# A hybrid decoder layer on eight cores: the next tile's conv blocks are issued inside the current tile's second SSD chunk

## The chip, the cores and the metric

One Trainium2 chip, all eight cores. Each core computes one of the eight prompt sequences (2048 tokens) and 16 of the 128 single-token samples, with the same weights and without traffic between cores. The time is that of the slowest core, in microseconds of device time. TensorE, VectorE, ScalarE, GpSimd and the DMA queues run their own instruction streams in order and meet through semaphores.

## The reference, cut to what matters

One layer of a Mamba-2 style decoder, then a convolutional FFN:

```python
hn = rmsnorm(x, norm1_w)
proj = hn @ w_in                     # z 1536 | xBC 2048 | dt 24 | v 512
xbc, conv_new = causal_dwconv(xbc, conv_buf, conv_w, conv_b)   # width 4
xbc = jax.nn.silu(xbc)               # x: 24 heads x 64, B and C: 4 groups x 64
dt = jax.nn.softplus(dt_raw + dt_bias)
y_ssd, h_new = ssd_scan(xs, dt, a, bm, cm, h0)                 # chunks of 128
y_ssd = rmsnorm((y_ssd + d_skip * xs) * jax.nn.silu(z), ssd_norm_w)   # in 4 groups
y_pool, pool_new = pool_mixer(v, pool_buf, pos0, pool_w, pool_scale)
x = x + jnp.concatenate([y_ssd, y_pool], axis=-1) @ w_out
hn = rmsnorm(x, norm2_w)
u, ffn_new = causal_dwconv(hn @ w_up, ffn_buf, ffn_conv_w, ffn_conv_b)  # width 3
gate, val = jnp.split(u, 2, axis=-1)
x = x + (jax.nn.silu(gate) * val) @ w_down
```

In `ssd_scan` a chunk's output for a head is (C B^T, weighted by exp of differences of a cumulative sum) times x, plus the contribution of the state that enters the chunk. The exponentials are taken anew for each head and chunk; the state goes from chunk to chunk. The results are the final rows of both requests and all new states.

## The kernel before, in words

The program has two phases with a barrier between them. The first does the 16 sample rows, and then the prompt in 8 tiles of 256 tokens (`T1`), each with two chunks of 128. The second does the FFN in 4 tiles of 512 tokens. Every operation is recorded by a small planner (`Prog`, lines 34 to 183) in the order in which the Python code is written. It appends each to its engine's list and adds semaphore waits from the named tiles read and written. There is no scheduler: the order of the code is the order of each engine's queue. PSUM is one tensor of eight banks (`ps`, banks 0 to 7), and a bank is one name, so whoever writes it waits for all who read it.

A prompt tile `ti` goes through these steps:

- `stage_BCD`: dt projections, softplus (Exp and Ln on ScalarE), `stage_D_front`, the conv stage `stage_C`, `stage_D_back`.
- `stage_D_front`: the four v blocks are projected and copied to `V`. Ten window sums on GpSimd are put into the list `D_pool`; one is taken out for each conv block and the rest in `stage_D_back`, where VectorE makes `mT16` of them and TensorE applies the pooling weights.
- `stage_C`: 16 blocks of 128 channels of xBC. For a block: 8 matmuls of 256 columns into one of the banks 3, 4, 7; a copy to `Rst` and a scaled copy in place (Identity, called the affine below) on ScalarE; three SCALAR_TENSOR_TENSOR passes on VectorE for the taps (line 473); one block later silu on ScalarE into `xsT`; two blocks later two float32 transposes into bank 5 or 6 and a copy to `x_tok` on ScalarE (even blocks) or VectorE (odd). Blocks 0 to 11 are x, 12 and 13 B, 14 and 15 C.
- `ssd_chunk(ti, 0)` and `ssd_chunk(ti, 1)`: z is projected into banks 0 to 2 and goes through silu into `zsil`. Then come six batches of four heads. `batch_front(k)` has 12 decay matmuls into bank 6 or 7, four Exp on ScalarE into `Eh` and four products on VectorE into `Mh`; `batch_back(k)` has the eight output matmuls of the batch. VectorE then multiplies by `zsil` into `ybuf` (line 669), ScalarE and VectorE norm it, TensorE transposes it and the state is updated. In the first chunk the next tile's input is normed and transposed into the other `hnT` (`pre_heads` and `gap`); in the second the first chunk's output projection is made in the `gap`.

In the FFN, `ffn_norm_front` loads and norms four row blocks of 128, `ffn_norm_back` transposes them through banks 6 and 7 (eight transposes for a row block, and a VectorE product for each bank), `ffn_up` makes 22 pairs of blocks, and `ffn_down` sums 22 matmuls into bank 6 and 22 into bank 7 for each row block. It is written after the norm front and before the norm back of the next tile.

Helper lines that the rows name: L187 a matmul, L191 a transpose, L195 an activation, L199 a tensor-tensor product or sum, L209 a scalar-tensor-tensor pass, L213 a copy, L653 and L655 the output matmuls.

## Time and profile before

| | us |
| --- | --- |
| runs shown: median of 3 (lowest, highest) | 1984.73 (1971.91, 1985.81) |
| profiled execution, its own time | 1972.61 |
| its span, slowest core | 1970.7 (cores 1958.3 to 1970.7) |
| TensorE matmuls busy in the span | 1313.0 (67%) |
| VectorE busy | 961.6 (49%) |
| ScalarE busy | 950.3 (48%) |
| GpSimd busy | 329.2 (17%) |
| prompt tiles of the first phase, about | 276 to 1240 |

Shares of the whole span are means over stages with different limits: the sample rows are limited by transfers, the prompt tiles by nothing in particular, and the FFN's up stage by TensorE. In the prompt tiles, 964 us, TensorE is busy 691, ScalarE 526, VectorE 485 and GpSimd 166 us. A tile takes about 124 us. A timeline row reads: start in us, length in us, engine, line, operation, tiles, shapes and count; in brackets the idle time before it and who ended it. A row with a count above one holds several instructions in a row.

### The profile page before, as it was taken

How to read it: one execution, taken by the hardware profiler on the slowest of the kernel's cores; microseconds unless marked ns; L12 is line 12 of the kernel's file. 1: busy time of each engine (PE TensorE's matmuls, PEld its weight loads, DVE VectorE, ACT ScalarE, POOL GpSimd, SP SyncE). 2: the span in 40 equal slices, each digit the busy share in tenths (PEclk: the TensorE clock that was granted, in tenths of full speed). 3: DMA queues.
4: the chain of work that ended last, by engine and by line, in shares of the span. 5: the costliest groups of instructions: out<-in, count | busy, mean ns of one | idle time of the engine just before them, and what ended most of it. 6: DMA issues, size and time to landing. Idle time of an engine off the chain costs nothing. (4 is left out here: it accounts for less than half of the span.)

```text
span 1970.7 us, 31729 instructions; the slowest of 8 cores (1958.3 to 1970.7 us)
## 1 busy us (share of the span) xinstructions
PE 1313.0 (67%) x8249; PEld 748.3 (38%) x8249; DVE 961.6 (49%) x1984; ACT 950.3 (48%) x2077; POOL 329.2 (17%) x877
## 2 busy tenths in 40 slices
PE   0220265867768677586776867289689888997763
PEld 0110043545545445454554544143244343443331
DVE  0028364354543555435464364069269379287120
ACT  0110165474554745547455464268358468376122
POOL 1217120120201202012020120231011011011000
PEclk9955677987968879798797988679799999998775
DMA  7945110100101001010010100399410200200110
GB/s 111 135 105 183 55 46 1 65 1 2 65 1 65 1 1 65 1 65 1 1 65 1 44 1 1 86 172 163 113 54 1 97 33 13 97 1 6 63 44 8
DMA packets 48449, 100.36 MB, mean 51 GB/s; under 512 B 7840, under 2 KB 20672, under 8 KB 48161
## 3 DMA queue, kind: packets, MB, share of 16 engines
q0 software_dynamic: 20832, 30.07, 10.6%
q1 hardware_dynamic: 25617, 60.89, 9.5%
q10 hardware_dynamic: 1824, 7.37, 1.0%
q8 instruction: 71, 1.16, 0.2%
q14 instruction: 105, 0.86, 0.1%
HBM read 103.90 MB, written 25.56 MB: 66 GB/s over the span
## 5 line engine op out<-in xcount | busy, mean ns | idle before, releaser
L187 PE MATMUL ps<-hn2T,w_up_sb 128*128 128x512 bf16 (+1 forms) x1760 | 329.2, 340 | 12.2 <-DVE hn2T L199 7.7
L209 DVE SCALAR_TENSOR_TENSOR ps<-RR,vecB,ps 128x512 f32<-128x512 f32 x352 | 257.6, 752 | 43.3 <-ACT ps L195 23.1
L209 DVE SCALAR_TENSOR_TENSOR ps<-Rst,vecA,ps 128x256 f32<-128x256 f32 x384 | 183.7, 487 | 94.4 <-ACT ps L195 59.5
L187 PEld LDWEIGHTS ps<-hn2T,w_up_sb 128*128 128x128 bf16 x1760 | 142.2, 99 | 198.7 <-issue 53.0
L187 PE MATMUL ps<-w_dn_sb,actT 128*128 128x512 bf16 (+1 forms) x748 | 176.0, 399 | 35.5 <-DMA w_dn_sb<-w_down 18.1
L195 ACT ACT_TABLE_LOAD x63 | 80.8, 1283 | 193.4 <-PE ps L187 80.4
L187 PE MATMUL ps<-hnT,WA 128*128 128x256 bf16 x1280 | 168.5, 282 | 6.6 <-ACT V L195 6.6
L195 ACT ACTIVATE ps<-ps,vecB 128x512 f32<-128x512 f32 x176 | 132.6, 753 | 16.4
L199 DVE TENSOR_TENSOR Mh<-Eh,CBsb 128x128 bf16<-128x128 bf16 x384 | 86.6, 225 | 109.4 <-ACT Eh L195 92.5
L195 ACT ACTIVATE RR<-ps 128x512 f32<-128x512 f32 x176 | 105.2, 598 | 70.6 <-PE ps L187 47.7
L187 PEld LDWEIGHTS ps<-hnT,WA 128*128 128x128 bf16 x1280 | 129.1, 102 | 25.8 <-issue 8.4
L195 ACT ACTIVATE Eh<-ps,sm 128x128 bf16<-128x128 f32 x384 | 107.9, 376 | 45.5 <-PE ps L655 43.1
L187 PEld LDWEIGHTS ps<-w_dn_sb,actT 128*128 128x128 bf16 (+1 forms) x748 | 74.8, 101 | 135.9 <-issue 57.4
L187 PE MATMUL ps<-WA,hnT 128*128 128x512 bf16 (+1 forms) x512 | 122.3, 403 | 0.8 <-DVE hnT L199 0.8
L187 PE MATMUL ps<-WA,ycatT 128*128 128x512 bf16 x512 | 116.4, 387 | 5.3 <-DVE cdecH L213 3.5
L199 POOL TENSOR_TENSOR H<-H,cdecH 128x768 f32<-128x768 f32 x16 | 23.5, 1471 | 449.4 <-DVE cdecH L213 449.4
L191 PE MATMUL ps<-ident,xin 128*128 128x128 f32 (+1 forms) x200 | 42.3, 378 | 82.5 <-ACT xin L195 36.9
L187 PE MATMUL ps<-tri,dtA 128*128 128x128 bf16 x768 | 91.0, 249 | 9.0 <-ACT Eh L195 7.7
L191 PE MATMUL ps<-ident,xsT 128*128 128x128 f32 x224 | 48.9, 303 | 71.3 <-ACT xsT L195 48.7
L199 DVE TENSOR_TENSOR ag<-ps,ag 128x512 f32<-128x512 f32 (+1 forms) x34 | 23.4, 691 | 129.1 <-PE ps L187 72.7
L187 PE MATMUL ps<-negtri,identb 128*128 128x128 bf16 x384 | 85.3, 250 | 0.0
L653 PE MATMUL ps<-x_tok,Mh 128*128 128x64 bf16 x384 | 63.1, 207 | 31.7 <-DVE Mh L199 26.4
(211 smaller groups left out, 2067.4 us busy)
## 6 DMA issues: line engine op xcount, KB each, us to landing
w_up_sb<-w_up POOLq DMA_DIRECT2D x10, 1024.0 KB, 45.6
xin<-x_p SPq DMA_DIRECT2D x16, 512.0 KB
xres<-x_p SPq DMA_DIRECT2D x16, 512.0 KB
x2s<-xres SPq DMA_DIRECT2D x16, 512.0 KB
ag<-x2s SPq DMA_DIRECT2D x32, 256.0 KB
y_p<-ag SPq DMA_DIRECT2D x32, 256.0 KB
Hb<-st_ssm SPq DMA_DIRECT2D x12, 512.0 KB
ssm_s<-Hb ACTq DMA_DIRECT2D x12, 512.0 KB, 3.0
```

What stands on the lines that cost most here:

```text
L187: return lambda e: e.matmul(out, lhsT, rhs, start=start, stop=stop)
L191: return lambda e: e.transpose(out, in_, ident)
L195: return lambda e: e.activation(out, in_, func, **kw)
L199: return lambda e: e.tensor_tensor(out, a, b, op)
L209: return lambda e: e.scalar_tensor_tensor(out, in0, scalar, in1, op0, op1)
L653: p.group("pe", [lambda e, yo=yo, h=h, col=col: e.matmul(yo, Mh[h % NB][:], x_tok[:, j, col:col + 64], start=False, stop=False, skip_group ...
```

## The change

The last argument of the second chunk, `hidden`, is a generator that issues the first 12 conv blocks (x) of the next tile. The scan calls it between its batches: two blocks after each output batch 0 to 4, three steps (two blocks and the drain) after batch 5. The conv stage proper then has only blocks 12 to 15 in tiles 1 to 7 and all 16 in tile 0. In the second chunk the blocks use banks 3 and 4 for the projection and bank 5 for the transposes. `x_tok` exists twice. To make room `xsT` has three buffers for four, `zsil` and `junkB` are bfloat16, and the window sums share scratch tiles. In the FFN the transposes go through banks 0 to 3, and the last matmul of each down group is an operation of its own, so that the first 21 no longer wait for the last product.

```diff
-            stage_C(ti, hT, HN)
+            for _ in stage_C_gen(ti, hT, HN, cs, (3, 4, 7), (5, 6)):
+                pass
             stage_D_back(ti)
 
-        def stage_C(ti, hnT, HN):
+        def stage_C_gen(ti, hnT, HN, cs, CB3, TB):
             pend_silu = []
             pend_tr = []
-            CB3 = (3, 4, 7)
-            for c in range(16):
-                b = CB3[c % 3]
+            xtk = x_tok[ti % 2]
+            xtkey = f"x_tok{ti % 2}"
+            for idx, c in enumerate(cs):
+                b = CB3[idx % len(CB3)]
...
-                        X = xsT[c % 4]
-                        xk = f"xsT{c % 4}"
+                        X = xsT[c % 3]
+                        xk = f"xsT{c % 3}"
...
-                            tb = 5 + (c % 2)
+                            tb = TB[c % len(TB)]
...
                 if len(pend_tr) > 1:
                     pend_tr.pop(0)()
+                yield
             while pend_silu:
                 pend_silu.pop(0)()
             while pend_tr:
                 pend_tr.pop(0)()
+            yield
...
+            def hid(n):
+                if hidden is not None:
+                    for _ in range(n):
+                        next(hidden, None)
             batch_back(0)
+            hid(2)
             for k in range(2, 6):
                 batch_front(k)
                 batch_back(k - 1)
+                hid(2)
             batch_back(5)
+            hid(3)
...
-            zsil = sbp("zsil", [128, SSDW])
+            zsil = sbp("zsil", [128, SSDW], BF16)
...
-                stage_BCD(ti)
+                stage_BCD(ti, list(range(16)) if ti == 0 else list(range(12, 16)))
...
-                ssd_chunk(ti, 1, gap=lambda ti=ti: do_out(ti, 0, (6, 7)))
+                hidden = None
+                if nxt:
+                    hidden = stage_C_gen(ti + 1, hnT[(ti + 1) % 2], [f"hnT{(ti + 1) % 2}_0", f"hnT{(ti + 1) % 2}_1"],
+                                         list(range(12)), (3, 4), (5,))
+                ssd_chunk(ti, 1, gap=lambda ti=ti: do_out(ti, 0, (6, 7)), hidden=hidden)
...
-        def ffn_norm_back(ntok, banks=(6, 7)):
+        def ffn_norm_back(ntok, banks=(0, 1, 2, 3)):
...
-                    b = banks[half]
+                    b = banks[(j % 2) * 2 + half]
...
-                                      start=(fc == 0), stop=(fc == 21)) for fc in range(22)],
-                            reads=AK + WDN, writes=pk(b))
+                                      start=(fc == 0), stop=False) for fc in range(21)],
+                            reads=AK[0:21] + WDN[0:21], writes=pk(b))
+                    p.op("pe", MM(ps[0:nr, b, :], actT[:, 21, j * 128:j * 128 + nr], w_dn_sb[:, 21, hh * 512:(hh + 1) * 512],
+                                  start=False, stop=True), reads=AK[21:] + WDN[21:], writes=pk(b))
```

The order of ScalarE's queue in the second chunk of tile 0, from the silu of z on. `Eh` are the scan's exponentials, `Rst` and `ps` a conv block's copy and affine, `xsT` its silu:

```order
 L195 ACTIVATE zsil<-ps 128x1536
-L195 ACTIVATE Eh<-ps,sm 128x128 x24
+L195 ACTIVATE Eh<-ps,sm 128x128 x8
+L195 ACTIVATE Rst<-ps 128x256
+L195 ACTIVATE ps<-ps,vecA 128x256
+L195 ACTIVATE Rst<-ps 128x256
+L195 ACTIVATE ps<-ps,vecA 128x256
+L195 ACTIVATE xsT<-ps 128x256
+L195 ACTIVATE Eh<-ps,sm 128x128 x4
```

The 24 exponentials, one run before, now stand in five runs with silu of conv blocks between them.

TensorE's queue at the same place, after the change, from the end of output batch 1. The `hnT,WA` rows are the projections of two blocks, the `xsT` rows their transposes, and the `tri,dtA` row begins the next batch of decay matmuls:

```order
L660 MATMUL ps<-x_tok,Mh 128x64
L662 MATMUL ps<-x_tok,Dmat 128x64
L187 MATMUL ps<-hnT,WA 128x256 x8
L191 MATMUL ps<-ident,xsT 128x128 x2
L187 MATMUL ps<-hnT,WA 128x256 x8
L191 MATMUL ps<-ident,xsT 128x128 x2
L187 MATMUL ps<-tri,dtA 128x128 x2
```

Before, the `tri,dtA` row of the next batch followed the output matmuls directly.

GpSimd's queue after the change, at the end of the conv stage of tile 1. `SRES` and `SSCR` are the window sums, and the `Rst` and `halo` rows belong to conv block 15:

```order
L213 COPY Rst<-halo 128x3
L213 COPY halo<-Rst 128x3
L199 TENSOR_TENSOR SSCR<-V 128x270
L199 TENSOR_TENSOR SSCR<-SSCR 128x268
L199 TENSOR_TENSOR SRES<-SSCR 128x264
L199 TENSOR_TENSOR SSCR<-V 128x270
L199 TENSOR_TENSOR SSCR<-SSCR 128x268
L199 TENSOR_TENSOR SSCR<-SSCR 128x264
L199 TENSOR_TENSOR SRES<-SSCR 128x256
```

Before, a pair of `Rst` and `halo` copies stood between any two sums; now seven sums stand in a row at the end.

## Rows read from the trace of the kernel before

**Rows 1.** Busy time by stretches: conv stage and head, second chunk's scan twice.

```profile
core 5: us, PE busy (x) PEld busy (x) DVE busy (x) ACT busy (x) POOL busy (x), PEclk, DMA share, GB/s
510.00:549.60 39.60, 23.23 (x173) 17.23 (x170) 27.39 (x65) 26.20 (x63) 12.19 (x43) 0.88 0.11 38
...
601.03:613.54 12.51, 9.30 (x99) 7.49 (x99) 5.41 (x24) 8.06 (x25) 0.00 (x0) 0.73 0.01 2
...
478.03:489.61 11.58, 8.84 (x99) 6.69 (x99) 5.41 (x24) 8.06 (x25) 0.00 (x0) 0.85 0.01 2
```

**Rows 2.** Timeline of ScalarE in the conv stage, columns as told above.

```profile
515.10 1.28 ACT L195 ACT_TABLE_LOAD   x1 [0.94 <-DVE ps L209]
...
516.68 0.38 ACT L195 ACTIVATE Rst<-ps 128x256 f32<-128x256 f32 x1
517.15 0.54 ACT L195 ACTIVATE ps<-ps,vecA 128x256 f32<-128x256 f32 x1
517.62 0.38 ACT L195 ACTIVATE xsT<-ps 128x256 f32<-128x256 f32 x1
517.88 0.38 ACT L195 ACTIVATE x_tok<-ps 128x256 bf16<-128x256 f32 x1
...
520.90 0.39 ACT L195 ACTIVATE Rst<-ps 128x256 f32<-128x256 f32 x1
...
540.28 0.39 ACT L195 ACTIVATE Rst<-ps 128x256 f32<-128x256 f32 x1
```

**Rows 3.** Timeline of ScalarE in the second chunk's scan and norm.

```profile
601.03 1.28 ACT L195 ACT_TABLE_LOAD   x1
...
605.43 1.15 ACT L195 ACTIVATE Eh<-ps,sm 128x128 bf16<-128x128 f32 x4 [0.92 <-PE ps L655]
...
617.91 1.12 ACT L195 ACTIVATE ybuf<-ybuf,ssq 128x384 f32<-128x384 f32 x2
```

**Rows 4.** Timeline of VectorE in the conv stage and the second chunk.

```profile
513.34 3.26 DVE L209 SCALAR_TENSOR_TENSOR ps<-Rst,vecA,ps 128x256 f32<-128x256 f32 x6 [6.06 <-ACT ps L195]
...
522.15 0.42 DVE L213 CAST x_tok<-ps 128x256 bf16<-128x256 f32 x1
...
546.01 0.42 DVE L209 SCALAR_TENSOR_TENSOR mT<-SB,V 128x256 bf16<-128x256 f32 x1
...
607.68 1.00 DVE L199 TENSOR_TENSOR Mh<-Eh,CBsb 128x128 bf16<-128x128 bf16 x4 [0.31 <-ACT Eh L195]
...
613.54 1.76 DVE L199 TENSOR_TENSOR ybuf<-ps,zsil 128x1536 f32<-128x1536 f32 x1 [0.47 <-PE ps L655]
```

**Rows 5.** Timeline of GpSimd in the conv stage, one window sum.

```profile
523.66 0.62 POOL L199 TENSOR_TENSOR SA<-SB 128x264 f32<-128x264 f32 x1
```

**Rows 6.** The page's costliest groups: the table loads, busy and mean ns.

```profile
L195 ACT ACT_TABLE_LOAD x63 | 80.8, 1283 | 193.4 <-PE ps L187 80.4
```

**Rows 7.** Timeline of TensorE: transposes, projection, decay matmuls twice, transposes of ybuf.

```profile
522.98 0.41 PE L191 MATMUL ps<-ident,xsT 128*128 128x128 f32 x2 [0.78 <-DVE ps L209]
523.23 1.04 PE L187 MATMUL ps<-hnT,WA 128*128 128x256 bf16 x8
...
604.39 0.27 PE L187 MATMUL ps<-tri,dtA 128*128 128x128 bf16 x2 [0.22 <-ACT Eh L195]
...
605.00 0.22 PE L187 MATMUL ps<-negtri,identb 128*128 128x128 bf16 x1
...
608.11 0.37 PE L187 MATMUL ps<-tri,dtA 128*128 128x128 bf16 x2 [0.32 <-ACT Eh L195]
...
609.23 0.31 PE L187 MATMUL ps<-negtri,identb 128*128 128x128 bf16 x1
...
620.57 1.47 PE L191 MATMUL ps<-ident,ybuf 128*128 128x128 f32 x12
```

**Rows 8.** Timeline of TensorE between two FFN tiles.

```profile
1582.18 1.94 PE L191 MATMUL ps<-ident,xin 128*128 128x128 f32 x8 [3.57 <-DVE hn2T L199]
```

**Rows 9.** Timeline of VectorE at the end of an FFN up stage.

```profile
1533.60 1.28 DVE L199 TENSOR_TENSOR actT<-ag,ps 128x512 bf16<-128x512 f32 x2
```

More of the change, by code:

```diff
@@ L493, in post @@
                                 if c % 2 == 0:
[L494 to L498 removed]
+                                    p.op("act", ACT(xtk[:, :, c * 128:(c + 1) * 128], src, AF.Copy),
+                                         reads=pk(tb), writes=[xtkey])
+                                else:
+                                    p.op("dve", CP(xtk[:, :, c * 128:(c + 1) * 128], src),
+                                         reads=pk(tb), writes=[xtkey])
                             else:
@@ L536, in stage_D_front @@
                 ck = f"V{g}"
-                bufs = [(SAB[g][0], f"SA{g}"), (SAB[g][1], f"SB{g}")]
+                nsteps = g + 1
                 step = 1
-                bi = 0
                 lo = 0
-                while step < w:
-                    nb, nk = bufs[bi % 2]
-                    bi += 1
+                for si in range(nsteps):
+                    if si == nsteps - 1:
+                        nb, nk = SRES[g], f"SRES{g}"
+                    else:
+                        nb, nk = SSCR[si % 2], f"SSCR{si % 2}"
                     lo2 = lo + step
@@ L574, in stage_D_back, with ssd_chunk @@
                                 scale=pscale[:, g:g + 1]), reads=pk(b) + ["vecA"], writes=["ycatT_p"])
-        def ssd_chunk(ti, j, pre_heads=None, gap=None, defer_out=False):
+        def ssd_chunk(ti, j, pre_heads=None, gap=None, defer_out=False, hidden=None):
             hT = hnT[ti % 2]
+            xtk = x_tok[ti % 2]
+            xtkey = f"x_tok{ti % 2}"
             tok0 = ti * T1 + j * 128
@@ L602, in ssd_chunk @@
             p.op("dve", TT(w2, tmp, dtj, ALU.mult), reads=["dte", f"dt_tok{j}"], writes=["w2"])
-            xt3 = x_tok[:, j, :].rearrange("p (h d) -> p h d", h=H)
+            xt3 = xtk[:, j, :].rearrange("p (h d) -> p h d", h=H)
             def b3(v):
@@ L626, in ssd_chunk @@
             p.op("pool", TT(xw[:].rearrange("p (h d) -> p h d", h=H), xt3, b3(w2), ALU.mult),
-                 reads=["x_tok", "w2"], writes=["xw"])
+                 reads=[xtkey, "w2"], writes=["xw"])
             NB = 8
@@ L652, in batch_back @@
                     lastb = (h % 8 == 7)
-                    p.group("pe", [lambda e, yo=yo, h=h, col=col: e.matmul(yo, Mh[h % NB][:], x_tok[:, j, col:col + 64],
+                    p.group("pe", [lambda e, yo=yo, h=h, col=col: e.matmul(yo, Mh[h % NB][:], xtk[:, j, col:col + 64],
                                                                               start=False, stop=False, skip_group_check=True),
-                                   lambda e, yo=yo, h=h, col=col, lastb=lastb: e.matmul(yo, Dmat[:, h, :], x_tok[:, j, col:col + 64],
+                                   lambda e, yo=yo, h=h, col=col, lastb=lastb: e.matmul(yo, Dmat[:, h, :], xtk[:, j, col:col + 64],
                                                                                          start=False, stop=lastb, skip_group_check=True)],
-                            reads=[f"Mh{h % NB}", "x_tok", "Dmat"], writes=pk(col // 512))
+                            reads=[f"Mh{h % NB}", xtkey, "Dmat"], writes=pk(col // 512))
             batch_front(0)
@@ L951, in build_nc @@
             Rst = [sbp(f"Rst{i}", [128, 3 + T1]) for i in range(2)]
-            xsT = [sbp(f"xsT{i}", [128, T1]) for i in range(4)]
+            xsT = [sbp(f"xsT{i}", [128, T1]) for i in range(3)]
             halo = sbp("halo", [128, 16, 3])
-            x_tok = sbp("x_tok", [128, 2, SSDW], BF16)
+            x_tok = [sbp(f"x_tok{i}", [128, 2, SSDW], BF16) for i in range(2)]
             BT16 = sbp("BT16", [128, 2, T1], BF16)
@@ L958, in build_nc @@
             V = sbp("V", [128, 4, 15 + T1])
-            SAB = [[sbp(f"SA{g}", [128, 15 + T1]), sbp(f"SB{g}", [128, 15 + T1])] if g > 0 else
-                   [sbp("SA0", [128, 15 + T1]), None] for g in range(4)]
+            SRES = [sbp(f"SRES{g}", [128, 15 + T1]) for g in range(4)]
+            SSCR = [sbp(f"SSCR{i}", [128, 15 + T1]) for i in range(2)]
             D_fin = []
```

16 lines of the change are left out of this document (6 added, 10 removed).

## The prediction, made before the changed kernel ran

> **What bounds the kernel now.** I read the page first, then the busy time by stretches of one 256-token tile, then the timelines of ScalarE, TensorE and VectorE inside that tile. No engine is full over the span, so what a change is worth must be read from the stretch it touches. Two stretches matter. In the conv stage of a tile (half of the first window of [rows 1]) TensorE is granted 0.88 of its 2.4 GHz and VectorE, with three scalar-tensor-tensor passes for each block, sets the pace: blocks follow one another at about 1.75 us, from block 3's copy at 520.90 to block 15's at 540.28 [rows 2]. In the scan of the second chunk, from the table load at 601.03 to the gating multiply at 613.54 [rows 3, 4], nobody is full: in 12.51 us VectorE works 5.41, ScalarE 8.06, TensorE 9.30 [rows 1]. The same stretch of the tile before takes 11.58 us [rows 1]; I take 12.0 for it. It is a chain: TensorE's decay matmuls, four exponentials on ScalarE, four products on VectorE, back to TensorE.
>
> **Term 1, what leaves the conv stage.** In tiles 1 to 7 only blocks 12 to 15 stay there. Block 15's copy then comes where block 3's comes now: 540.28 - 520.90 = 19.4 us earlier [rows 2]. What follows block 15 (its three passes, the last casts, the pool means) is unchanged, if the pooling sums on GpSimd keep up. Four of the ten sums go with the four blocks, six are left behind them: 6 x 0.62 us [rows 5] after about 522.2 (block 15's copy 520.90 and 0.38, a halo copy of about 0.2 and one sum) is 525.9. The last of the mT products on VectorE starts at 546.01 now [rows 4], 5.7 us after block 15's copy, so at 526.6 then. The sums stay hidden, by 0.7 us. Gain: 7 x 19.4 = 136 us.
>
> **Term 2, what the scan stretch becomes.** Twelve blocks are put between the batches of exponentials, two after each batch of output matmuls. ScalarE's queue for one round reads: 4 exponentials, copy and affine of block c, silu of block c-1, copy of x_tok, copy and affine of c+1, silu of c. Exponential and silu alternate. In the trace every such alternation has its own ACT_TABLE_LOAD of 1283 ns (63 of them [rows 6]), and the load begins only when the wait of its instruction has ended: at 515.10, after 0.94 us of idleness [rows 2], and silu starts after it. So a load is added in full to a chain, not hidden in a wait. Counted along the new order: five switches to silu and five back, 10 new loads a tile, 70 in all, 70 x 1.283 = 90 us of ScalarE.
>
> The round, from the start of its first load, at full TensorE clock:
> load 1.28, four exponentials 4 x 0.28 (from 1.15 for four [rows 3], overlapped), copy 0.47, affine 0.47 (516.68, 517.15, 517.62 [rows 2]), load 1.28, silu 0.3: 5.0 us. Now comes a new wait. The projection of c+1 goes to one of only two banks, 3 and 4, and that bank is freed by the silu of c-1, which has just run. So TensorE starts the eight matmuls now: 0.14 and 1.04 us [rows 7]. x_tok's copy (0.26) lies inside this. Then copy, affine, silu: 1.25 us. Sum about 7.6 us. TensorE's own path (projection, transpose 0.41, then the 12 decay matmuls, 604.39 to 605.22, 0.83 us [rows 7]) is ready for the next round at about the same moment. VectorE has 2 x 1.6 + 4 x 0.23 + 0.4 = 4.5 us of work in a round and waits [rows 4].
> With TensorE at its lower level, 1.2 GHz, the decay matmuls take 608.11 to 609.54 = 1.43 us [rows 7], 1.7 times as long. Projection, transpose and decay then add 0.8 + 0.3 + 0.6, and the round is 9.2 us.
> The stretch: a first part until silu of block 0 is done (load 1.28, 8 exponentials overlapped with the output matmuls to 4.2, projection 1.04, two copies and affines, the passes 1.6, load, silu) 8.7 us; four rounds; and a last part without exponentials (projection 1.1, copy and affine 1.0, silu 0.3, projection 1.2, copy and affine 1.0, passes 1.7, silu 0.4, transpose 0.5, copy 0.5) about 8.0 us.
> Full clock: 8.7 + 4 x 7.6 + 8.0 = 47.1 us. Half clock: 9.7 + 4 x 9.2 + 9.5 = 56.0 us.
> The clock granted in this stretch now is 0.73 and 0.85 [rows 1], between the two levels, with TensorE busy three quarters of it. I take a value nearer to full: rounds of 8.2, ends of 9.2 and 8.4, together 50.4 us. Against 12.0: 38.4 us more a tile, 7 tiles: 269 us.
> The tenth load falls before the Ln that ends the chunk. ScalarE's normalised halves are out at 617.91 + 1.12 = 619.03 and the transposes that need them start at 620.57 [rows 3, 7], because TensorE is in the deferred output projection. 1.28 us fits in these 1.5, so it costs 0; without the cover it would be 7 x 1.28 = 9 us.
>
> **Weighing a page.** After each load the next activation starts at once: the load at 515.10 ends at 516.38 and the copy of block 2 behind the silu starts at 516.68 [rows 2]. The Trainium skill, ScalarE: Activation LUTs, section What ACT_TABLE_LOAD costs, gives the same 1283 ns for the load but adds a drain of about 1380 ns to each switch; no room for that is left between those rows. By the page's figure the sum would be another 70 x 1.38 = 97 us worse (an estimate from the page).
>
> **Term 3, the FFN.** The transposes of the normalised rows use four banks in place of two. Now the second row block's start only at 1582.18, when VectorE has emptied a bank at the end of its queue, and take 1.94 us [rows 8]; with four banks they are done by then, so 2.0 us fall away in 3 of the boundaries (the fourth has one small block): 6 us. The last matmul of each down group alone waits for the last product: the two products take 1.28 us in a row [rows 9] and the first matmul waited for the second, so 0.65 us in 3 tiles; the first tile's down stage waits for weights. 2 us. Together -8 us.
>
> **Other edits at nothing.** zsil in bfloat16: the gating multiply takes 1.76 us with a 1536-wide PSUM input [rows 4], and this input stays float32; bounds 0 and half of that in 16 calls (-14 us), I take 0. Three xsT buffers for four: a buffer is rewritten three blocks later, after its transpose; 0. Buffers of x_tok, SRES and SSCR: the ScalarE, VectorE and GpSimd work is the same; 0.
>
> **Sum.** -136 + 269 - 8 = +125 us, against the profiled execution's own 1972.6 us: 2097.6, so about 2098. That execution lies 12 us below the median of the runs shown and near their lowest; I take its side and let the range hold the rest.
>
> **Rivals.**
> 1. TensorE's clock decides within the same mechanism. Full clock everywhere: 7 x (47.1 - 12.0 - 19.4) - 8 = +102, 2075 us; half clock: 7 x (56.0 - 31.4) - 8 = +164, 2137 us. For full: projections add TensorE work. Against: TensorE has some 4 us of work in a round of 8. Forecast with this spread: chance 0.70.
> 2. The queues overlap better than I wrote and ScalarE's own work sets the stretch: 10 loads 12.8, 24 exponentials 6.7, twelve times 1.22 for copy, affine and silu 14.6, six x_tok copies 1.6: 35.7, with the end 37. Then 7 x (37 - 31.4) - 8 = +31: 2004 us. Against: the two banks. Chance 0.14 for coming out between 1993 and 2045.
> 3. Faster. VectorE sets the stretch, as it sets the conv stage now, because the loads are fewer than I count or fall into waits: 12 x 1.6 + 6 x 0.4 + 24 x 0.23 = 27 us, with the end 28. 7 x (28 - 31.4) - 8 = -32: 1941 us. The point that decides is a stretch of 31.4 + 8/7 = 32.5 us, that is rounds of less than 3.9 us in place of 7.6. The room is real: VectorE works 5.41 us of 12.51 [rows 1]. Against it: ScalarE's own 35.7 us is past the point before any wait is counted, and only fewer than seven of the ten loads would bring it below. Chance 0.07; 0.04 that it ends within 1%. The Trainium skill, Perfetto Trace Analysis, section Optimization Strategy, speaks for this rival: it says that stages with different most-contended engines may gain from being interleaved.
> 4. Worse than half clock: the loads carry more than they show, or the longer stretch leaves TensorE at the lower clock also in the z and output projections that follow: 4 x 7 us of those a tile at 1.3 times their length would be 8 us a tile, 56 in all, so above 2150. Chance 0.05.
>
> **Chances.** About 1% is what a measurement of this kernel can tell from no change. Slower by over 1%: 0.70 + 0.14 + 0.05 = 0.89. Within: 0.04. Faster: 0.07. The range for 8 in 10 takes in the spread of the clock and the upper half of rival 2: 2020 to 2160.
>
> **What would show it.** Table loads 133 in place of 63. The exponentials' groups of four in the second chunk of tiles 0 to 6 some 8 us apart, each group and each first silu of a round behind a load. The stretch from the load behind zsil to the gating multiply 47 to 56 us in those tiles and about 12 in tile 7. The wait of the second Rst copy of a round on TensorE, about 1 us. The conv stage shorter by 19 us. VectorE's and ScalarE's busy work otherwise unchanged. It is wrong if the loads are fewer, if the round is near 4 us, or if the pooling sums show up as a wait before mT.

## The result and the profile after

| | before | after |
| --- | --- | --- |
| median of 10 runs each, us (lowest, highest) | 1983.76 (1971.91, 2058.86) | 2118.82 (2113.03, 2186.74) |
| ratio of times, 95% interval | | 1.0708 (1.0681 to 1.0734) |
| profiled execution, us | 1972.61 | 2113.03 |
| granted TensorE clock, mean of a core | 0.826 to 0.833 | 0.793 to 0.801 |
| table loads on ScalarE | 63 | 133 |

In some executions the cores of one die have a lower clock and take longer (the highest times); the ratio leaves them out. The change makes the kernel 7.1% slower. The profiled execution is 140 us longer; +125 was forecast. The page of the kernel after (columns: busy us and mean ns of one, then the idle time before the group and who ended most of it):

```profile
PE 1339.5 (63%) x8249; PEld 771.8 (37%) x8249; DVE 971.0 (46%) x1984; ACT 1037.8 (49%) x2147; POOL 332.0 (16%) x877
...
L209 DVE SCALAR_TENSOR_TENSOR ps<-Rst,vecA,ps 128x256 f32<-128x256 f32 x384 | 185.7, 488 | 220.8 <-ACT ps L195 192.9
...
L187 PE MATMUL ps<-hnT,WA 128*128 128x256 bf16 x1280 | 195.5, 312 | 130.4 <-ACT xsT L195 123.8
...
L195 ACT ACT_TABLE_LOAD x133 | 170.6, 1283 | 207.0 <-PE ps L187 88.0
```

and the conv projections on the page of the kernel before:

```profile
L187 PE MATMUL ps<-hnT,WA 128*128 128x256 bf16 x1280 | 168.5, 282 | 6.6 <-ACT V L195 6.6
```

ScalarE is busy 87 us longer; the 70 additional loads are 90 of that [rows 6]. The conv projections waited 6.6 us in all before and now wait 130 us, nearly all of it for a silu of `xsT`. One of their matmuls takes 312 ns on the mean, at a lower granted clock, and took 282 before.

Tile by tile, each time from the named operation's start: the conv stage (from dt to the pool result) went from 41.1 to 43.4 us in tiles 1 to 7 down to 20.9 to 21.7, 21.1 us less on the mean. From `zsil` in the second chunk to the gating multiply, 12.2 to 14.0 us became 54.9 to 56.6 in tiles 0 to 6 and stayed 13.0 in tile 7; the mean loss is 42.2. From the gating multiply to the next tile's dt it takes 0.6 us more. The first chunk is as before. That is 7 x (42.2 - 21.1 + 0.6) = +152 us. Some 10 come back behind the prompt tiles: 3 between the last tile and the first up matmul, 4 in the up and down stages, 3 in the tail.

The busy time of the kernel after, in the columns of [rows 1]: one round of tile 2, then the scan stretch of tile 3, from the load behind `zsil` to the gating multiply, in its six parts (first part, four rounds, last part). The stretch is 53.62 us here and within 0.1 of that in tiles 0, 4, 5 and 6.

```profile
core 0: us, PE busy (x) PEld busy (x) DVE busy (x) ACT busy (x) POOL busy (x), PEclk, DMA share, GB/s
...
653.61:662.45 8.84, 5.95 (x38) 4.64 (x39) 2.86 (x8) 6.41 (x14) 0.75 (x4) 0.50 0.01 2
...
791.68:800.50 8.82, 4.33 (x47) 3.20 (x47) 4.64 (x14) 6.95 (x17) 0.69 (x4) 1.00 0.00 0
800.50:809.34 8.84, 4.91 (x38) 4.15 (x39) 2.86 (x8) 6.41 (x14) 0.75 (x4) 0.63 0.00 0
809.34:818.18 8.84, 5.36 (x45) 4.25 (x43) 4.16 (x11) 6.41 (x14) 0.75 (x4) 0.69 0.01 3
818.18:826.99 8.81, 5.82 (x48) 4.62 (x46) 4.16 (x11) 6.39 (x14) 0.75 (x4) 0.71 0.00 0
826.99:834.68 7.69, 2.92 (x34) 2.17 (x29) 3.88 (x11) 6.40 (x13) 0.75 (x4) 1.00 0.00 0
834.68:845.30 10.62, 5.61 (x26) 3.39 (x27) 5.23 (x13) 3.49 (x9) 0.56 (x3) 0.61 0.00 1
```

ScalarE in the round of tile 2, from its first load to the first load of the next:

```profile
653.61 1.28 ACT L195 ACT_TABLE_LOAD   x1
654.91 1.14 ACT L195 ACTIVATE Eh<-ps,sm 128x128 bf16<-128x128 f32 x4
655.92 0.40 ACT L195 ACTIVATE Rst<-ps 128x256 f32<-128x256 f32 x1
656.42 0.54 ACT L195 ACTIVATE ps<-ps,vecA 128x256 f32<-128x256 f32 x1
656.97 1.28 ACT L195 ACT_TABLE_LOAD   x1
658.27 0.38 ACT L195 ACTIVATE xsT<-ps 128x256 f32<-128x256 f32 x1
658.55 0.38 ACT L195 ACTIVATE x_tok<-ps 128x256 bf16<-128x256 f32 x1
660.81 0.39 ACT L195 ACTIVATE Rst<-ps 128x256 f32<-128x256 f32 x1 [1.89 <-PE ps L187]
661.29 0.54 ACT L195 ACTIVATE ps<-ps,vecA 128x256 f32<-128x256 f32 x1
661.76 0.38 ACT L195 ACTIVATE xsT<-ps 128x256 f32<-128x256 f32 x1
662.45 1.28 ACT L195 ACT_TABLE_LOAD   x1 [0.32 <-PE ps L187]
```

and TensorE's two projections of this round, then those of the first round of tile 3:

```profile
653.74 1.86 PE L187 MATMUL ps<-hnT,WA 128*128 128x256 bf16 x8 [3.09 <-ACT xsT L195]
...
658.80 1.87 PE L187 MATMUL ps<-hnT,WA 128*128 128x256 bf16 x8 [2.77 <-ACT xsT L195]
...
800.63 1.03 PE L187 MATMUL ps<-hnT,WA 128*128 128x256 bf16 x8 [3.09 <-ACT xsT L195]
...
805.68 1.87 PE L187 MATMUL ps<-hnT,WA 128*128 128x256 bf16 x8 [3.81 <-ACT xsT L195]
```

Three things are to be seen. Two loads stand in the round, and nothing idles in front of them; ahead of the load that opens the next round it is 0.32 us. The second `Rst` waits 1.89 us for a projection, and that projection starts at 658.80, directly after the silu at 658.27 that frees its bank. And it takes 1.87 us, where it took 1.04 before [rows 7]. In tile 2 TensorE has its lower level, 0.50, through the whole round. In tile 3 the mean is 0.63, and yet the round is the same 8.84 us: the first projection runs in 1.03 us, hidden under load and exponentials, and the second, which ScalarE waits for, in 1.87. The mean clock of these rounds does not tell their length; the level at the one projection that is waited for does. The one round at 1.00 (826.99) took 7.69 us; no load follows it, so the 0.32 us ahead of one is not in it. Of the 8.84 us 2.57 are loads and 2.21 waits.

### The profile page after: what moved, and what is told of

It reads as the page before. It is cut to its first block and busy times, and to the rows that moved or that the text cites. A ratio compares the mean times of both kernels' runs of the same rounds, so it can differ in the third digit from the quotient of the medians.

```text
span 2111.5 us, 31248 instructions; the slowest of 8 cores (2088.2 to 2111.5 us)
## 1 busy us (share of the span) xinstructions
PE 1339.5 (63%) x8249; PEld 771.8 (37%) x8249; DVE 971.0 (46%) x1984; ACT 1037.8 (49%) x2147; POOL 332.0 (16%) x877
## 5 line engine op out<-in xcount | busy, mean ns | idle before, releaser
L187 PE MATMUL ps<-hnT,WA 128*128 128x256 bf16 x1280 | 195.5, 312 | 130.4 <-ACT xsT L195 123.8
L187 PEld LDWEIGHTS ps<-hnT,WA 128*128 128x128 bf16 x1280 | 134.4, 110 | 168.5 <-issue 141.2
L187 PE MATMUL ps<-WA,ycatT 128*128 128x512 bf16 x512 | 124.7, 406 | 3.7 <-DVE cdecH L213 3.4
L187 PE MATMUL ps<-WA,hnT 128*128 128x512 bf16 (+1 forms) x512 | 119.2, 396 | 0.8 <-DVE hnT L199 0.8
L187 PE MATMUL ps<-tri,dtA 128*128 128x128 bf16 x768 | 98.3, 260 | 5.5 <-ACT Eh L195 4.2
L191 PE MATMUL ps<-ident,xsT 128*128 128x128 f32 x224 | 57.8, 350 | 66.4 <-ACT xsT L195 48.2
L213 POOL COPY halo<-Rst 128x3 f32<-128x3 f32 x128 | 24.0, 188 | 453.9 <-ACT Rst L195 451.2
L195 ACT ACTIVATE Rst<-ps 128x256 f32<-128x256 f32 x128 | 49.4, 386 | 86.5 <-PE ps L187 83.9
L187 PE MATMUL ps<-negtri,identb 128*128 128x128 bf16 x384 | 91.0, 260 | 0.0
L195 ACT ACTIVATE junk<-ag 128x512 bf16<-128x512 f32 (+1 forms) x34 | 21.4, 629 | 127.6 <-DVE ag L199 127.2
```

The source lines that it names most:

```text
L187: return lambda e: e.matmul(out, lhsT, rhs, start=start, stop=stop)
L191: return lambda e: e.transpose(out, in_, ident)
L195: return lambda e: e.activation(out, in_, func, **kw)
L213: return lambda e: e.tensor_copy(out, in_)
```

## The experiments

Two theories stood against each other for where the 42 us a tile go: the table loads (with whatever they carry), and the two-bank wait made long by the low clock. A third was that other edits of the change matter. What a kernel is said to take less or more than the change is the difference of the medians (2118.82 for the change); of two values, one is the difference of the lowest times.

### The interleaving switched off, all else kept

```diff
-                stage_BCD(ti, list(range(16)) if ti == 0 else list(range(12, 16)))
+                stage_BCD(ti, list(range(16)))
...
-                if nxt:
+                if False:
                     hidden = stage_C_gen(ti + 1, ...
```

> The change with its main part undone: all 16 conv blocks stay in the conv stage of every tile, and nothing is put into the scan; the FFN edits, the smaller buffers and the bfloat16 tiles stay. If the interleave is the whole loss (my theory), the time falls back to the kernel before, less 3 us for the FFN (the four FFN tiles took 593.2 us before and 590.0 in the changed kernel): 1965 to 1972 in a fast profiled run, ratio 0.995 to 1.000. Rival, the other edits cost part of the loss (shared sum buffers, three xsT buffers, a slower start of the FFN tiles): above 1985, ratio over 1.005.

Measured: 1974.09 us (lowest 1964.63), 0.9985 (0.9968 to 1.0002) of before's 1976.11 in the same comparison; 63 loads, and every stage as before. The whole loss belongs to the interleaving. The FFN edits are in this kernel too. From the first up matmul to the last instruction its slowest core takes 677.2 us, and 676.5 before; on the mean of the eight cores it is 673.6 for 676.4. What the edits do at their own places is told with the FFN term below.

### The hidden blocks' silu as a copy: no alternation of tables

```diff
-                        p.op("act", ACT(X[:], accp, AF.Silu), reads=pk(b), writes=[xk])
+                        p.op("act", ACT(X[:], accp, fn), reads=pk(b), writes=[xk])
...
-                                         list(range(12)), (3, 4), (5,))
+                                         list(range(12)), (3, 4), (5,), fn=AF.Copy)
```

> The interleaved blocks use Copy in place of Silu (their x values then miss the silu; nothing else differs), so the ten table loads of a tile go and every other instruction and wait stays. If each load lies in full on ScalarE's chain, a round loses 2 x 1.28 us, 8.84 to 6.3, and the time falls by 7 x (9 x 1.28) = 81 us, to about 2038; the projection's wait on its bank may give some back, so 2030 to 2060. Rival, the loads lie in waits for TensorE and the two-bank chain sets the round: less than 25 us gained, above 2090. Rival, each switch costs 2.66 us as the page has it: 168 us gained, about 1950.

The x values of tiles 1 to 7 lack their silu here, so this kernel serves for its time only. Measured: 2021.59 us (lowest 2012.29), 1.0221 (1.0152 to 1.0290) of before: 97 us less than the change, with 63 loads, and more than the 81 expected. ScalarE's batches of exponentials in tile 3, and the second `Rst` of the round between them:

```profile
757.37 1.14 ACT L195 ACTIVATE Eh<-ps,sm 128x128 bf16<-128x128 f32 x4
...
761.46 0.38 ACT L195 ACTIVATE Rst<-ps 128x256 f32<-128x256 f32 x1 [1.05 <-PE ps L187]
...
762.67 1.14 ACT L195 ACTIVATE Eh<-ps,sm 128x128 bf16<-128x128 f32 x4
```

and its window there, with one of TensorE's projections behind it:

```profile
755.00:770.00 15.00, 10.37 (x118) 8.41 (x119) 10.61 (x31) 10.38 (x32) 2.08 (x11) 1.00 0.01 2
```

```profile
757.63 1.03 PE L187 MATMUL ps<-hnT,WA 128*128 128x256 bf16 x8 [0.49 <-ACT xsT L195]
```

The round is 5.3 us for 8.84. Without the loads TensorE is granted its full clock here (1.00), and the projection is back at 1.03 us. Of the 3.5 us, 2.57 are the two loads, and 0.84 are the second `Rst`'s wait, 1.05 us for 1.89. So taking out 70 loads is worth 97 to 101 us, 1.4 us each. The nine a tile that stand on the chain are 81 of these; most of the rest comes with the clock, through that wait. But the kernel is still 2.2% slower than before with no additional load at all.

### A third bank for the hidden projections

The even decay batches give up bank 7 from batch 2 on.

```diff
-                ab = 6 + (k % 2)
+                ab = 6 + (k % 2) if (hidden is None or k < 2) else 6
...
-                                         list(range(12)), (3, 4), (5,))
+                                         list(range(12)), (3, 4, 7), (5,))
```

> The interleaved blocks rotate over three banks (3, 4, 7), and the decay matmuls of batches 2 to 5 in the second chunk all use bank 6. Silu and the ten loads stay. If the projection's wait for the silu of the block before last is the second half of the round (1.89 us on the second Rst copy), the round falls from 8.84 to about 6.9, set by ScalarE 6.3 to 6.6 or by TensorE at 1.2 GHz 7.0: with the drain some 10 us a tile, 70 us in all, 2113 to 2040 or 2050. Rival, the loads alone set the pace: less than 20 us.

Measured: 2064.19 us (lowest 2059.26), 1.0444 (1.0414 to 1.0474) of before, 54 us less than the change, where some 70 were expected; from `zsil` to the gating multiply it takes 48.3 us for 54.9 to 56.6, the round 7.48. ScalarE in a round of this kernel:

```profile
779.79 0.39 ACT L195 ACTIVATE Rst<-ps 128x256 f32<-128x256 f32 x1
...
782.07 1.28 ACT L195 ACT_TABLE_LOAD   x1 [0.95 <-PE ps L187]
```

and TensorE ahead of that load:

```profile
780.05 0.66 PE L191 MATMUL ps<-ident,xsT 128*128 128x128 f32 x2 [4.05 <-ACT x_tok L195]
780.50 0.42 PE L187 MATMUL ps<-tri,dtA 128*128 128x128 bf16 x2
```

The wait of the second `Rst` is gone, as it had to be if the bank was its cause. Six tenths of a microsecond came back in another place: the exponentials wait 0.95 us for the decay matmuls, for 0.32. These start right behind a block's transposes, which waited 4.05 us for the copy of `x_tok` that frees bank 5, the only transpose bank of the hidden blocks. So the queue ahead of the decay matmuls holds them here, and not their own bank.

### TensorE kept busy with unread matmuls

Six 512-column matmuls whose result nobody reads stand ahead of each round's second projection, in a bank that the next decay batch overwrites.

```diff
                     for i in range(n):
+                        if i == 1 and k < 5:
+                            db = 6 + ((k + 1) % 2)
+                            p.group("pe", [MM(ps[:, db, :], identb[:], y1b[:, 0:512]) for _ in range(6)],
+                                    reads=["identb", "y1b"], writes=pk(db))
                         next(hidden, None)
```

> Six extra matmuls of 512 columns, whose result nobody reads, stand before the second projection of each round, where TensorE waits 2.8 to 3.1 us. All loads, banks and waits stay. If TensorE's lower clock (0.50 granted in a round) comes from its idleness there, the granted clock rises toward 1.0, the projection falls from 1.86 to 1.04 us and the decay batch from 1.43 to 0.83: the round from 8.84 to about 7.6, which is 7 x 7 = 50 us less, about 2065. Rival, the clock stays at 0.50 and the extra 2.6 us fit into the wait: no change, 2105 to 2125. Rival, they do not fit: slower by up to 20 us.

Measured: 2111.79 us (lowest 2110.22), 1.0694 (1.0660 to 1.0727) of before. About 2065 was expected, and hardly anything of the total came back, though the rounds did get shorter: from load to load, three of them in tile 3 take 8.58, 7.69 and 7.70 us for 8.84, 8.84 and 8.81. The window of the rounds in one tile, and of the last part behind them:

```profile
800.00:824.00 24.00, 14.82 (x131) 11.03 (x132) 12.53 (x34) 19.20 (x39) 2.23 (x12) 0.93 0.00 1
824.00:841.00 17.00, 8.92 (x43) 5.82 (x45) 6.87 (x17) 7.18 (x16) 1.30 (x7) 0.58 0.00 0
```

```profile
813.67 1.03 PE L187 MATMUL ps<-hnT,WA 128*128 128x256 bf16 x8 [0.49 <-ACT xsT L195]
```

Where the unread matmuls stand the clock is 0.93 and the projection takes 1.03 us. In the last part, which has none, it is 0.58, and the time from the last batch to the gating multiply rose from 17.0 to 18.4 us; the part ahead of the rounds grew by 0.3. So the same was done with unread matmuls in the last part as well (2, 3 and 8 of them):

```diff
-                        if i == 1 and k < 5:
+                        if i == 1 or k == 9:
...
+                                           for _ in range((2, 3, 8)[i] if k == 9 else 6)],
```

> The extra matmuls of the run before in every round, and also in the drain (2, 3 and 8 of them before the last two projections and the last transposes), where the clock had fallen to 0.58. All loads, banks and waits of the change stay. Full-clock working of the prediction: rounds of 7.6, ends of 8.7 and 8.0, the stretch 47.1 us against 53.5, so 7 x 6.4 = 45 us less: about 2070. Rival, the extra matmuls delay the real ones in the drain as much as the clock gives back: 2095 to 2115 as in the run before.

Measured: 2086.56 us (lowest 2084.48), 1.0539 (1.0460 to 1.0618) of before. The stretch of tile 3:

```profile
777.70:827.80 50.10, 32.32 (x259) 22.11 (x265) 24.95 (x67) 36.05 (x76) 4.21 (x23) 0.95 0.00 1
```

At 0.95 of the clock the stretch still takes 50.1 us, where the change has 53.6 at a mean of 0.76. Holding the clock in this way gives back 28 to 32 us in all, where 45 were expected: some 26 in the seven stretches, and 6 behind them, where the way from the gating multiply to the next tile's dt takes 17.1 us in most tiles for 17.9. The unread matmuls take TensorE's time too, so this is what is left after their own cost.

### Blocks in groups of four

Hidden blocks after output batches 1, 3 and 5 only, so that fewer switches are needed.

```diff
             batch_back(0)
-            hid(2)
...
-                hid(2)
+                if k % 2 == 0:
+                    hid(4)
             batch_back(5)
-            hid(3)
+            hid(5)
```

> The same twelve interleaved blocks with their silu, two banks, but in groups of four: after the output matmuls of batches 1, 3 and 5 in place of two after each of batches 0 to 4. ScalarE then switches 6 times more than in the kernel before in place of 10 (105 loads in the trace in place of 133). If a load costs its 1.28 us in full on the chain and the block work is unchanged, 4 x 1.28 = 5.1 us a tile and 36 in all come back: about 2080. As taking all ten out gave 92 to 100 us, 9 to 10 us for a load over the seven tiles, the same by proportion is 37 to 40 us. Rival, the position of the blocks and not the number of loads matters: within 10 us of 2115, or slower, as the scan waits for four blocks in a row.

Measured: 2152.89 us (lowest 2151.07), 1.0910 (1.0796 to 1.1025) of before. The expected value missed, in sign; the rival that was named, slower because four blocks stand in a row, is what came. The page has the fewer loads, and the time has not:

```profile
L195 ACT ACT_TABLE_LOAD x105 | 134.7, 1283 | 201.4 <-PE ps L187 85.2
```

ScalarE inside a group:

```profile
829.65 0.38 ACT L195 ACTIVATE Rst<-ps 128x256 f32<-128x256 f32 x1 [1.89 <-PE ps L187]
...
833.12 0.38 ACT L195 ACTIVATE Rst<-ps 128x256 f32<-128x256 f32 x1 [2.16 <-PE ps L187]
...
836.60 0.38 ACT L195 ACTIVATE Rst<-ps 128x256 f32<-128x256 f32 x1 [1.89 <-PE ps L187]
```

Blocks follow one another here every 3.47 us (829.65, 833.12, 836.60), twice the 1.75 of the conv stage [rows 2]: silu, then the projection at half clock, then copy, affine, silu, one after the other. In the change one of a round's two projections runs while ScalarE loads and takes exponentials (653.74 beside 653.61). Grouping took 28 loads out and put the projections that lay under them on the chain. The loads and the bank wait cover each other in part, so their prices must not be added.

### No load and no bank wait: silu later, three banks

The third pass of a hidden block writes `xsT`, `x_tok` is kept raw, and one silu over all of it follows in the next tile's conv stage.

```diff
+                    lt = late and k == 2
+                    p.op("dve", STT(xsT[c % 3][:] if lt else accp, R[:, k:k + T1], cw(k, c), accp, ALU.mult, ALU.add),
...
+                        if not late:
                             p.op("act", ACT(X[:], accp, AF.Silu), reads=pk(b), writes=[xk])
...
+            if ti > 0:
+                p.op("act", ACT(x_tok[ti % 2][:], x_tok[ti % 2][:], AF.Silu), reads=[f"x_tok{ti % 2}"],
+                     writes=[f"x_tok{ti % 2}"])
```

> Two blocks after each batch as in the change, three banks, and no silu among the exponentials: the third pass on VectorE writes xsT, x_tok is filled without silu, and one silu over the whole x_tok is made in the conv stage of the next tile, where ScalarE waits some 3 us for the pooling. No load is added (63), and the work of ScalarE in a round is 3.3 us. If with loads and bank wait gone VectorE sets the round (2 x 1.6 + 4 x 0.23 + 0.4 = 4.5 us), the stretch is 33 to 35 us and the tile as long as before, since the conv stage gives back 21: 1965 to 1985. Rival, TensorE's in-order queue keeps the round at the 5.3 us of the run without silu: stretch 38 and 1995 to 2010. Rival, the scan absorbs the blocks into its idle time: below 1950.

Measured: 2005.77 us (lowest and profiled 1988.94), before 2000.48 in this comparison; ratio 1.0066 (0.9997 to 1.0134), 63 loads. 1965 to 1985 was expected, so this missed too. One stretch:

```profile
735.80:770.90 35.10, 21.38 (x219) 17.03 (x222) 22.80 (x66) 20.94 (x56) 4.21 (x23) 0.90 0.01 1
```

35.1 us is a little past the 32.5 that the prediction had as the break-even, and the time is a little above before's or equal to it. VectorE is busy 22.8 of the 35.1, ScalarE 20.9: rounds of 3.7 to 5.6 us and then 14.8 for the last part. With both named causes removed, the idea at best breaks even over the whole kernel. In the prompt tiles themselves, from the first dt to the last gating multiply, it loses: 987 us on the mean of the eight cores, for 961 before; the FFN, which has its edits here too, is 10 us shorter. In the last part the hidden blocks still share one transpose bank (waits of 2.1 and 3.1 us ahead of their transposes); no run separates that.

### The same, spread over a longer stretch

Of the 12 blocks two go before the z projection, eight into the scan (1, 2, 1, 2, 1, 1) and two before the deferred output projection, with the drain behind it (the added calls of the diff, in this order).

```diff
+            hid(2)
...
-            hid(2)
+            hid(1)
...
-                hid(2)
+                hid((1, 2, 1, 2, 1, 1)[k - 1])
...
-            hid(3)
+            hid(1)
...
+            hid(2)
...
+            hid(1)
```

> As the version without silu among the exponentials, with the blocks placed where VectorE waits for TensorE: two before the z projection of the second chunk, eight in the scan (1, 2, 1, 2, 1, 1 after batches 0 to 5), two before the deferred output projection, whose transposes follow it. If VectorE's free 6.8 us under the z projection and its waits under the output projection take four blocks, the scan grows by some 7 us in place of 21, and 3 to 4 us of projections lie on TensorE's path at the two other places: 21 - 11 = 10 us a tile less than before, 70 in all: about 1905, ratio 0.965. Rival, the moved blocks push what stood behind them in the in-order queues (the decay sums, the norm) by their full length: 1960 to 1980, no gain.

Measured: 2010.74 us, 1.0159 (1.0098 to 1.0221) of before; about 1905 was expected, and even the rival's 1960 to 1980 was too low. From `zsil` to the gating multiply it takes 28.4 to 31.4 us, less than the 35.8 to 37.3 of the version before, but the part from there to the next dt grew to 27.7 from 17.7. TensorE there:

```profile
780.91 0.66 PE L191 MATMUL ps<-ident,xsT 128*128 128x128 f32 x2 [3.92 <-ACT x_tok L195]
781.36 8.65 PE L187 MATMUL ps<-WA,ycatT 128*128 128x512 bf16 x32
```

The 8.65 us of output projection that used to cover the norm stand behind two transposes that wait 3.92 us. The queue is in order: what is put ahead of a cover delays the cover.

### The other way: keep the conv stage and feed TensorE

The conv stage stays whole. First all `x_tok` copies go to ScalarE, since VectorE sets the pace there:

```diff
-                                if c % 2 == 0:
+                                if True:
                                     p.op("act", ACT(xtk...
```

> The blocks back in the conv stage (as in the first run), and all twelve x_tok copies of a tile on ScalarE, none on VectorE. The conv stage is set by VectorE, 1.75 us a block of which half a copy is 0.17. If VectorE sets it, 12 blocks give back 12 x 0.17 = 2 us a tile, 16 us in all: 0.991 of the kernel before. Rival, ScalarE, then 1.5 us a block and tied to VectorE by the silu, becomes the pace: no change, 0.995 to 1.003.

Measured: 1958.95 us (lowest 1956.49), before 1977.97; ratio 0.9891 (0.9848 to 0.9934). VectorE of this kernel:

```profile
524.70 3.25 DVE L209 SCALAR_TENSOR_TENSOR ps<-Rst,vecA,ps 128x256 f32<-128x256 f32 x6 [0.19 <-ACT ps L195]
```

The number is as expected, 0.991, but not by the cause that was expected. 1.58 us from block to block were expected for 1.75. The traces of the eight cores have 1.72, because VectorE now waits for ScalarE's affine, as in the row: some 0.4 us a tile in place of 2. The conv stages of all eight tiles together are 334 us for 337. The larger part of the gain lies where this edit does nothing: 12 us between the last gating multiply and the end, of which a part is the FFN's edits, and the rest has no cause shown.

Next, apart from it, unread matmuls in the waits ahead of the z projection: 12 before the pooling matmuls, 4 and 8 before the decay sums of the two chunks.

```diff
+            keep_warm(12)
...
+        def keep_warm(n):
+            p.group("pe", [MM(ps[:, 0, :], identb[:], w_in_sb[:, 0, 0:512]) for _ in range(n)],
+                    reads=["identb", "w_in_a0"], writes=pk(0))
...
+            keep_warm(8 if j == 1 else 4)
```

> The blocks back in the conv stage, and extra matmuls (their result is read by nobody) where TensorE waits before the z projections: 12 of 512 columns before the pooling matmuls, 4 and 8 before the decay sums of the two chunks. The z projection takes 6.9 to 7.5 us for 24 matmuls now; at 2.4 GHz throughout it would be 24 x 0.22 = 5.2. If the clock granted after a wait can be held up in this way, 1.5 to 2 us for each of 16 chunks come back: 24 to 32 us, 1940 to 1950, ratio 0.985. Rival, the extra matmuls overrun the waits (5.6, 2.0 and 3.7 us) at the low clock and cost as much: 0.997 to 1.01.

Measured: median 1965.6 us, but its four runs reach from 1943.52 to 2011.68 and give no usable ratio. 1940 to 1950 was expected. The profiled one is the lowest; in it the way from the first chunk's gating multiply to the second `zsil` is 21.8 us for 24.4. Then both together:

> Both edits together. If they touch different stages they add: 16 and 24 to 32 us less, about 1930, ratio 0.977. Rival, the shorter conv stage only moves the end of the wait to the last window sums on GpSimd: the ratio of the extra matmuls alone.

Measured: 1942.18 us (1937.03 to 1956.99), before 1977.97; ratio 0.9822 (0.9776 to 0.9867), faster than both kernels; 0.977 was expected. Its second z projection of a tile, and the prompt tiles as one window:

```profile
587.39 5.34 PE L187 MATMUL ps<-WA,hnT 128*128 128x512 bf16 x24
```

```profile
276.00:1240.00 964.00, 714.52 (x5264) 466.63 (x5261) 477.50 (x1244) 542.65 (x1389) 165.74 (x404) 0.88 0.07 25
```

The kernel before has at these places

```profile
590.72 7.47 PE L187 MATMUL ps<-WA,hnT 128*128 128x512 bf16 x24
...
276.00:1240.00 964.00, 691.12 (x5021) 459.17 (x5020) 485.37 (x1286) 526.30 (x1325) 165.68 (x398) 0.84 0.07 24
```

The z projection takes 5.34 us in the second chunk of every tile, for 7.3 to 8.0 before, and in four of the eight first chunks; in the other four it is still 7.2 to 7.4. The clock over the same 964 us is 0.88 for 0.84. On the mean of the eight cores, the prompt tiles are 26 us shorter (935 for 961), nearly as much as with the unread matmuls alone (936), so the copies add next to nothing; another 12 us are gone in the FFN.

## Why the prediction was right

The sign, the mechanism and the size held: the forecast case, the first rival's spread included, is what the trace shows. Two terms were too small, the gain in the conv stage by 12 us and the loss in the scan by 26. They cancel in part, so some of the total's nearness is luck.

- **Conv stage.** 19.4 us a tile were to leave; 21.1 did. The forecast misread a row: the copy at 520.90 [rows 2] is block 4's, and block 3's starts at 519.45, so the distance to block 15's is 20.8 us here, and 20.8 to 21.3 in tiles 1 to 7. The pooling sums were to stay hidden by 0.7 us. In five of the seven tiles they did. In tiles 2 and 3 the last product waited 0.76 us for GpSimd, a sign that the prediction had named for being wrong; it costs 1.5 us in all.

```profile
737.32 0.43 DVE L209 SCALAR_TENSOR_TENSOR mT<-SRES,V 128x256 bf16<-128x256 f32 x1 [0.76 <-POOL SRES L199]
```

- **Loads.** 133, ten more a tile, nine on the chain. The tenth is at 703.34, hidden as said. In the round above the first exponential starts at 654.91, 0.02 us behind the end of its load, and the silu at 658.27 likewise (656.97 and 1.28 are 658.25). Taking the 70 loads out gave 97 to 101 us. By the Trainium skill, ScalarE: Activation LUTs, section What ACT_TABLE_LOAD costs, which adds a drain to each switch, it would have been about 186 (an estimate from the page's 2.66 us for a switch). The measurement decides: these rows have no room for a drain, and the time has no trace of one.
- **The stretch, the term that was mis-sized.** Forecast 50.4 us, measured 53.6. Its parts, forecast and then measured in tile 3: first part 9.2 and 8.8, four rounds 32.8 and 34.2, last part 8.4 and 10.6. The items listed for these parts do not add up to the values used: 7.4 us for the round's 7.6, 7.7 for the last part's 8.0, and over 10 for the first part's 8.7, which needs overlaps that the forecast does not name. The step that failed is the choice of a value nearer to full clock because the stretch had 0.73 and 0.85 before [rows 1]. The two bounds were good: a round of 7.6 us at full clock (7.69 at 826.99, some 8.0 with the 0.32 that is missing there) and 9.2 at half (8.84). But three of tile 3's four rounds, and all of tile 2's, came at the half-clock end, also with a mean of 0.63 to 0.71 granted, because the projection on the chain ran at the lower level each time. It stands behind 2.8 to 3.8 us in which TensorE waits. That alone does not decide: the projection at 800.63 stood behind 3.09 us too and took 1.03, and in the round at 826.99 TensorE works 2.92 of 7.69 us at a clock of 1.00. What decides at which projection the level is low stays open. The last part is at its own half-clock bound of 9.5 and a little over: its blocks follow one another by the bank wait too. What stands behind the last block costs the rest: in tile 2 a copy of `x_tok` waits 2.32 us at the head of VectorE's queue, and the gating multiply comes right behind it.

```profile
699.64 0.42 DVE L213 CAST x_tok<-ps 128x256 bf16<-128x256 f32 x1 [2.32 <-PE ps L191]
699.98 1.75 DVE L199 TENSOR_TENSOR ybuf<-ps,zsil 128x1536 f32<-128x1536 f32 x1
```

  The difference to the forecast is 3.2 us a tile (some 5 in tile 2, 4 in tile 1), 26 us over the seven with before's stretch at 11.7 and not 12.0 on the mean.
- **The bank wait** was forecast at about 1 us in a round at full clock; it is 1.89 at half, and 1.05 at full clock, in the round at 826.99 and in the kernel with the copy.
- **FFN.** Forecast -8, and the places of the edits give it, in all eight cores' traces. From a down stage to the next full up stage TensorE took 11.6 to 14.0 us before, 12.7 on the mean; after the change it is 10.1 to 11.4, on the mean 10.3. From the second and third up stages to their down stages it was 6.0 and is 5.4. Three times the first and twice the second are -8.5 us. In the kernel without interleaving the first value is 10.1 to 12.8, 10.9 on the mean, and the second again 5.4. The first sixteen transposes now stand in one row, where eight of them waited for VectorE before [rows 8]. The second sixteen wait for VectorE's products all the same, eight in a row without a break from 1729.13 on (TensorE):

```profile
1723.69 1.91 PE L191 MATMUL ps<-ident,xin 128*128 128x128 f32 x16
1729.96 3.65 PE L191 MATMUL ps<-ident,RR 128*128 128x128 f32 x16 [4.36 <-DVE hn2T L199]
```

  Some of it is given back. The first 10 us of the up stage of this tile get 0.84 of the clock; the 9.7 us behind the same boundary before got 1.00:

```profile
1735.00:1745.00 10.00, 10.00 (x40) 4.20 (x41) 4.45 (x6) 5.30 (x8) 1.31 (x8) 0.84 0.01 2
```

```profile
1589.30:1599.00 9.70, 9.67 (x45) 4.43 (x46) 5.38 (x8) 6.45 (x9) 1.31 (x8) 1.00 0.00 0
```

  The second to fourth up stages take 0.5 us more each on the mean of the cores, and 1.2 more in the kernel without interleaving. That is why its total shows only 3 us. From the first up matmul to the end the changed kernel takes 662.5 us on the mean of the cores for 676.4 before, 14 less, and other kernels with the same FFN code have 663 to 674; what the rest beyond the edits' 8 comes from stays open.
- **Sum.** On the slowest cores: -148 for -136, +295 for +269, +4 for 0 behind the scan, about -10 for -8: +141 for +125, with the span's +141.
- **The rivals.** The second, ScalarE's own work alone, would have needed the bank wait hidden; the three-bank kernel still has rounds of 7.48 us. The third, VectorE as the bound, is what the kernel with late silu comes near: rounds of 3.7 to 5.6 us, and not faster even then. The fourth, the lower clock in the projections that follow, has little: the page of the kernel after has 124.7 us of output projections for 116.4 before and 119.2 us of z projections for 122.3, +5 in place of 56. The third's break-even of 32.5 us was well placed. The advice of the Trainium skill, Perfetto Trace Analysis, section Optimization Strategy, that stages with different most-contended engines may gain from interleaving, is not borne out here in any of the forms tried (ratios of 1.0066 to 1.0910).

What the runs leave of the loss of some 140 us in one picture: without the loads 97 to 101 less, without the bank wait 54 less, with the clock held 28 to 32 less. These add up to about 183, so they overlap: at 0.50 of the clock the wait is longer, and with the loads gone the clock is back at 1.00; one projection of a round lies under a load. Without loads and bank wait together, a ratio of 1.0066 (0.9997 to 1.0134) is left.

## What to carry to other kernels

When work is to be put into the idle time of a chain, write down the queue of each engine for one round and look for what alternates: here exponential and silu, a load of 1.28 us at each turn, in full on the chain. Then look for the resource that the guest has fewer of than at home (two projection banks for three, one transpose bank for two): the wait that its rotation hid comes back. An engine idle half of the time (VectorE, 5.4 of 12.5 us) is room only if the guest's own chain fits in; here two short stages in a row beat one long one. And read an experiment's gain in the stage that it edits, on all cores, before its cause is believed: the copies on ScalarE had the expected total and hardly any of it in their stage.

## What the runs showed of the hardware

- With matmuls whose result nobody reads in TensorE's waits, its granted clock stayed at or near the upper level (0.93 and 0.95 for 0.76), and they paid even though they stand in the queue: the round went from 8.84 to 7.70 us, the second chunk's z projection from 7.3 to 8.0 down to 5.34.
- They helped only where they stood: in the 17 us without them the clock was 0.58, and of the 2.5 us gained in three rounds 1.8 were lost again around them.
- A table load starts when the wait of its instruction is over, not before (515.10 [rows 2], and 651.92 in the kernel after, both after 0.94 us of idle time), so a wait in front of a switch didn't hide it.
- Taking work off VectorE at its own pace-setting stage was worth some 0.4 us a tile and not the 2 that it freed, with the copies on ScalarE, which is loaded as heavily there (26.2 of 39.6 us [rows 1]): VectorE then waited for ScalarE, 0.19 us or more ahead of every second block.
